# Summing x's squares on GpSimd for ten tiles of a two-layer streaming encoder

## The edit

For the four "f1" tiles of both layers and the "p1" tiles 0 and 1 of layer 1, ScalarE writes the squares in f32: chunk 0 into the buffer that holds the reciprocal root later, chunks 1 to 6 into two slots by turns. GpSimd adds chunks 1 to 6 to the first in f32 and writes the last sum in bf16. Chunk 7's squares are written in bf16 as before. TensorE then multiplies the ones with two tiles, the sum and chunk 7's squares. To add beside the right units, GpSimd's program now follows the numbered units too, and issues each weight load at the unit that releases its slot; the load behind the mixer's last gate unit moves into that walk.

```diff
@@ -389,6 +389,16 @@
             at = (16 + 2 * kc, 2 * (kc - 16), 2 * kc)[0 if kc < 16 else 1 if kc < 24 else 2]
             return view(M, (at + tl) * K1, K1, BF16)
 
+        def summed_x(nl, what, t):
+
+            return what == "f1" or nl > 0 and t < 2
+
+        def x_sum_bf(t):
+            return sqx[:, 4 + t % 2, :]
+
+        def x_last_sq(t):
+            return sqx[:, 6 + t % 2, :]
+
         def x_of(l, what, t):
 
             if what == "mix" and t >= 2:
@@ -433,6 +443,7 @@
         sc_ready = Sig(sem("sc_ready"))
         sqy_ready = Sig(sem("sqy_ready"))
         sqx_ready = Sig(sem("sqx_ready"))
+        xsum_ready = Sig(sem("xsum_ready"))
         sqf_ready = Sig(sem("sqf_ready"))
         rstd_ready = Sig(sem("rstd_ready"))
         h_ready = Sig(sem("h_ready"))
@@ -468,7 +479,7 @@
         sqy_read = Sig(sem("sqy_read"))
 
         sigs = x_in + [s for pair in x_start for s in pair] + x_out + vec_in + wpool_in + ring_in + mod_in + last_start_in + [
-            cons_in, c_in, wf_in, sc_ready, sqy_ready, sqx_ready, sqf_ready, sum_ready, rstd_ready, h_ready,
+            cons_in, c_in, wf_in, sc_ready, sqy_ready, sqx_ready, xsum_ready, sqf_ready, sum_ready, rstd_ready, h_ready,
             softplus_ready, sums_ready, att_ready, relu_ready, const_ready, mod_ready, column_ready, xr_ready, h0_ready, yr_ready, x_ready, bias_ready,
             div_ready, conv_ready, mean_ready, term_ready, merged_ready, a_ready, vones_ready, masked_ready, qzero_ready, qhalf_ready, half_ready, wzero_ready,
             win_ready, sqy_read]
@@ -550,6 +561,12 @@
 
             def x_stats(nl, what, t):
                 out, full = open_bank(("st", nl, what, t), 6 if what == "p1" else 7)
+                if summed_x(nl, what, t):
+                    e.wait_ge(xsum_ready.sem, xsum_ready[nl, what, t, KD - 2])
+                    e.matmul(out[:], lhsT=ones_bf[:], rhs=x_sum_bf(t), start=True, stop=False)
+                    e.wait_ge(sqx_ready.sem, sqx_ready[nl, what, t, KD - 1])
+                    e.matmul(out[:], lhsT=ones_bf[:], rhs=x_last_sq(t), start=False, stop=True).then_inc(full, 1)
+                    return
                 for k in range(KD):
                     e.wait_ge(sqx_ready.sem, sqx_ready[nl, what, t, k])
                     mm = e.matmul(out[:], lhsT=ones_bf[:], rhs=sqx[:, k, :], start=k == 0, stop=k == KD - 1)
@@ -878,7 +895,23 @@
                     e.wait_ge(x_ready.sem, x_ready[nl - 1, "ff", t, k])
                 elif k % 4 == 0:
                     e.wait_ge(x_start[t][k // 4].sem, x_start[t][k // 4][0])
-                e.activation(out=sqx[:, k, :], in_=src[:, k, :], func=AF.Square).then_inc(
+                dst = sqx[:, k, :]
+                if summed_x(nl, what, t):
+                    if k == 0:
+                        if t >= 2:
+                            e.wait_ge(xr_ready.sem, xr_ready[nl, what, t - 2, KD - 1])
+                        elif what == "f1":
+                            e.wait_ge(xr_ready.sem, xr_ready[nl, "p1", t + 2, KD - 1])
+                        else:
+                            e.wait_ge(xr_ready.sem, xr_ready[nl - 1, "f1", t + 2, KD - 1])
+                        dst = rx[:, t % 2, :]
+                    elif k == KD - 1:
+                        dst = x_last_sq(t)
+                    else:
+                        if k > 2:
+                            e.wait_ge(xsum_ready.sem, xsum_ready[nl, what, t, k - 2])
+                        dst = late_products[:, k % 2, :]
+                e.activation(out=dst, in_=src[:, k, :], func=AF.Square).then_inc(
                     sqx_ready.sem, sqx_ready.mark((nl, what, t, k)))
 
             def square_y(l, what, t, k):
@@ -1695,8 +1728,41 @@
                     for i in mods_beside(l, u):
                         if i % 4 == 3 and i // 4 + 2 < len(GATE_MODS[l]):
                             mod_weights(first_of[l] + i // 4 + 2)
-                    if u % NT == NT - 1:
+                    if u % NT == NT - 1 and u < KD * NT - 1:
                         next_weights()
+
+            def add_square(nl, what, t, k):
+
+                if not summed_x(nl, what, t) or k == 0 or k == KD - 1:
+                    return
+                acc = rx[:, t % 2, :]
+                e.wait_ge(sqx_ready.sem, sqx_ready[nl, what, t, k])
+                if k > 1:
+                    e.wait_ge(xsum_ready.sem, xsum_ready[nl, what, t, k - 1])
+                e.tensor_tensor(out=x_sum_bf(t) if k == KD - 2 else acc, in0=acc, in1=late_products[:, k % 2, :],
+                                op=ALU.add).then_inc(xsum_ready.sem, xsum_ready.mark((nl, what, t, k)))
+
+            def group_of(l, u):
+
+                if u < U_F1[0]:
+                    if U_GATE <= u < U_OUT:
+                        t, b = late_gate_of(u)
+                        return "b", l, KD - 1, t, b
+                    return ("y", l) + out_of(u)
+                hf = 0 if u < U_F1[1] else 1
+                if u < U_F2[hf]:
+                    return "f1", l, hf, u - U_F1[hf]
+                return ("y2", l, hf) + ff2_order(l, hf)[u - U_F2[hf]]
+
+            def stretch(l, units):
+
+                _, sqx_at, _, _, _, _ = tables(l)
+                end = RING_NO[("q", l + 1)] + 1 if l < DEPTH - 1 else len(RING_ORDER)
+                for u in units:
+                    if loaded[0] < end and last_group(RING_ORDER[loaded[0] - RING]) == group_of(l, u):
+                        next_weights()
+                    for what, t, k in chunks_at(sqx_at, u):
+                        add_square(layer_of(what, l), what, t, k)
 
             def windows(l, c, t):
 
@@ -1817,9 +1883,8 @@
             for l in range(DEPTH):
                 attention(l)
                 gates(l)
-                end = RING_NO[("q", l + 1)] + 1 if l < DEPTH - 1 else len(RING_ORDER)
-                while loaded[0] < end:
-                    next_weights()
+                last = l == DEPTH - 1
+                stretch(l, range(0, U_LAST if last else U_QKV[0]))
                 if l < DEPTH - 1:
                     value_ones(l + 1)
                     query_zeros(l + 1)
```

## The program it belongs to

```python
def rmsnorm(x, g):
    xf = x.astype(jnp.float32)
    y = xf * lax.rsqrt(jnp.mean(xf * xf, axis=-1, keepdims=True) + RMS_EPS)
    return (y * g.astype(jnp.float32)).astype(x.dtype)

def hybrid_layer(x, c, ...):
    mod = jax.nn.silu(c) @ w_ada + b_ada
    shift_m, scale_m, gate_m, shift_f, scale_f, gate_f = jnp.split(mod, 6, axis=-1)
    h = rmsnorm(x, g_mix_pre) * (1.0 + scale_m[:, None]) + shift_m[:, None]
    z = h @ w_in
    ...   # attention, pooling and convolution branches, merged by sigmoid gates
    y = merged @ w_out
    x = x + gate_m[:, None] * rmsnorm(y, g_mix_post)
    h2 = rmsnorm(x, g_ff_pre) * (1.0 + scale_f[:, None]) + shift_f[:, None]
    y2 = jnp.square(jax.nn.relu(h2 @ w_ff1)) @ w_ff2
    return x + gate_f[:, None] * rmsnorm(y2, g_ff_post)
```

## Baseline

| what | before |
|---|---|
| time, median of 3 runs | 2105.85 us |
| time of the profiled execution | 2107.04 us |
| span of its slowest core (core 4) | 2105.5 us |
| TensorE busy | 2027.7 us, 96% |
| VectorE busy | 1153.9 us, 55% |
| ScalarE busy | 1044.3 us, 50% |
| GpSimd busy | 249.6 us, 12% |
| granted TensorE clock of the cores | 0.996 to 0.997 |
| TensorE's share of the chain that ended last | 87% |

### Its profile

How to read it: one execution, slowest core, us unless ns; L and a number is a source line. 1 busy time by engine, 2 the same in 40 slices (tenths; PEclk the granted TensorE clock), 3 DMA queues, 4 the chain that set the end, 5 groups by cost and what they waited for, 6 DMA issues and landing times.

```text
span 2105.5 us, 31737 instructions; the slowest of 8 cores (2099.8 to 2105.5 us)
## 1 busy us (share of the span) xinstructions
PE 2027.7 (96%) x9954; PEld 940.4 (45%) x9954; DVE 1153.9 (55%) x1673; ACT 1044.3 (50%) x1799; POOL 249.6 (12%) x472
## 2 busy tenths in 40 slices
PE   2989999999999999999998999999999999999997
PEld 1444444444444444444444444444444444444445
DVE  1467866877578400751047777666657762045215
ACT  2779994222486411552137899822237762133212
POOL 5032241000000000000021223300000000000000
PEclk9999999999999999999999999999999999999999
DMA  9403004565355444484431201243543554448443
GB/s 178 127 2 61 8 14 77 98 116 100 101 140 141 81 80 78 104 199 81 71 90 41 44 19 21 43 88 63 94 125 98 123 116 69 76 95 225 76 69 96
DMA packets 28751, 185.84 MB, mean 88 GB/s; under 512 B 4016, under 2 KB 6192, under 8 KB 10032
## 3 DMA queue, kind: packets, MB, share of 16 engines
q0 software_dynamic: 19216, 130.13, 34.2%
q1 hardware_dynamic: 9376, 53.69, 7.2%
HBM read 282.47 MB, written 25.17 MB: 146 GB/s over the span
## 4 chain that ended last, share of the span: by engine, by line
PE 87%; DVE 4%; DMA 3%; issue 2%; ACT 2%; POOL 1%; DVEq 0%; ACTq 0%; POOLq 0%; SPq 0%
PE ps L771 21%; PE ps L782 20%; PE ps L730 15%; PE ps L691 5%; PE ps L706 5%; PE ps L644 5%; PE ps L745 5%; PE ps L760 4%; PE ps L634 3%; DMA X<-xT 2%; PE ps L610 2%; DVE xr L1400 1%; PE ps L555 1%; PE ps L589 1%; DMA X<-c 0%
## 5 line engine op out<-in xcount | busy, mean ns | idle before, releaser
L771 PE MATMUL ps<-H,ring 128*128 128x512 bf16 x2048 | 446.6, 379 | 0.0
L782 PE MATMUL ps<-M,ring 128*128 128x512 bf16 x1952 | 422.9, 379 | 0.0
L1020 ACT ACTIVATE X<-ps,bias_sb 128x512 bf16<-128x512 f32 (+3 forms) x640 | 360.8, 631 | 29.8 <-PE ps L691 25.4
L730 PE MATMUL ps<-H,ring 128*128 128x512 bf16 x1536 | 362.9, 379 | 2.5 <-ACT Y L1107 2.4
L771 PEld LDWEIGHTS ps<-H,ring 128*128 128x128 bf16 x2048 | 200.2, 98 | 241.8
L782 PEld LDWEIGHTS ps<-M,ring 128*128 128x128 bf16 x1952 | 190.9, 98 | 230.4
L1107 ACT ACTIVATE Y<-ps 128x512 f32<-128x512 f32 x192 | 114.0, 597 | 296.3 <-PE ps L730 296.2
L730 PEld LDWEIGHTS ps<-H,ring 128*128 128x128 bf16 x1536 | 149.9, 98 | 183.5 <-issue 2.9
L975 ACT ACTIVATE Y<-ps 128x512 f32<-128x512 f32 x97 | 57.6, 594 | 345.1 <-PE ps L782 345.1
L706 PE MATMUL ps<-X,M 128*128 128x512 bf16 (+3 forms) x640 | 221.8, 348 | 4.2 <-POOL X L1774 4.1
L1672 POOL DMA_DIRECT2D ring<-w_tiles x94 | 50.2, 535 | 1153.6 <-PE ps L771 440.2
(11 more groups left out here) (165 smaller groups left out, 2242.0 us busy)
## 6 DMA issues: line engine op xcount, KB each, us to landing
ring<-w_tiles POOLq DMA_DIRECT2D x94, 1024.0 KB, 8.2
X<-w_ada POOLq DMA_DIRECT2D x20, 1024.0 KB, 9.5
xmix<-M SPq DMA_DIRECT2D x4, 2048.0 KB, 10.1
xff<-X SPq DMA_DIRECT2D x4, 2048.0 KB, 7.9
X<-xmix SPq DMA_DIRECT2D x4, 2048.0 KB, 13.0
Y<-xT POOLq DMA_DIRECT2D x4, 1024.0 KB, 31.3
X<-xT SPq DMA_DIRECT2D x2, 2048.0 KB, 11.7
M<-xT SPq DMA_DIRECT2D x2, 2048.0 KB, 8.3
```

The source lines that it names most:

```text
L730: mm = e.matmul(out[:], lhsT=k8(s)[:, k, b * 128:(b + 1) * 128], rhs=H[:, t, k, :], start=k == 0, stop=k == KD - 1)
L771: mm = e.matmul(out[:], lhsT=k8(s)[:, k, cc * 128:(cc + 1) * 128], rhs=H[:, hf * 2 + tl, k, :], start=k == 0, stop=k == KD - 1)
L782: mm = e.matmul(out[:], lhsT=k32(s)[:, kc, :], rhs=aT(kc, tl), start=kc == 0, stop=kc == 31)
L1020: e.activation(out=PT[:, n % 8, off:TT], in_=ps[n % 3][:, off:TT], func=AF.Exp, bias=bias_sb[:, g, h, j:j + 1], scale=0.125).then_inc(bank ...
```

## Timing with the edit

Change in run time: +1.9%.

| what | before | after |
|---|---|---|
| time, median | 2105.85 us | 2146.51 us |
| ratio of after to before | | 1.0189, 95% interval 1.0175 to 1.0204 |
| span of the profiled execution | 2105.5 us (core 4) | 2144.8 us (core 5) |
| granted TensorE clock | 0.996 to 0.997 | 0.985 to 0.987 |
| VectorE busy | 1153.9 us | 1207.2 us |

The kernel became slower by 1.9%, about 41 us, where 13 us less was forecast. Times are compared among executions in which neither half of the chip's cores was slowed.

What follows compares the result with a forecast made beforehand. The prediction took TensorE as the bound: 2105.85 us, less 13.0 for matmuls saved, plus 0.5 for the additions and later weight loads (taken as 0 to 1), is about 2093 us, range 2089 to 2104.

Steps and rivals of the forecast that it cites:

- 60 additions, about 64 us, off the path, since GpSimd is idle: Six f32 additions a tile on GpSimd, 1.06 us each, hidden in its 1153.6 us idle ahead of its weight loads.
- an addition has about two units, 3.5 us, and needs 0.62 for the square and 1.06 for itself: Squares come every 0.75 to 1 unit of 1.73 us; ScalarE's square k waits only for addition k - 2.
- TensorE doesn't wait here, so all 13.0 us come off: At ten norm tiles' statistics, six fewer matmuls save 1.30 us each, 13.0 us in all, wholly off the span.
- The opposite case: GpSimd slows VectorE, or late additions hold ScalarE; TensorE waits 1.06 us for each of 60: 2157 us; over 2% slower: 0.03.
- Two matmuls did take the place of eight: x's statistics in ten norm tiles take two matmuls for eight, at 0.216 us each: 1.30 us less a tile.
- the order of the weight loads: GpSimd's loads, ordered with additions, may issue a microsecond or two later; three-slot ring covers it; all additions' effects 0 to 1 us.
- TensorE bounds these stretches: In the stages touched, TensorE is busy throughout, 141 matmuls in 30 us; VectorE and ScalarE at most 84% busy.

## Afterwards

### Why the prediction was wrong

**The main cause.** The forecast was 2093 us, from 13.0 us of TensorE work saved and additions on GpSimd that cost nothing; the time was 2146.51. GpSimd's additions are not off the path: while one runs, VectorE operations with both inputs in SBUF are held to its end, 58 of them in the changed kernel, for 53.4 us in sum. With the additions replaced by fills that occupy GpSimd as long and only write, everything else as in the changed kernel, the time was 2098.61 us, beside 2105.71 for the kernel before. So the additions' reads cost 47.9 us, and the rest of the change gains 7.1.

**The step "60 additions, about 64 us, off the path, since GpSimd is idle".** This one failed. Idle time of GpSimd was read as free, but the price is paid by VectorE, which was 80 to 84% busy in the MLP's first projection: its busy time rose from 1153.9 to 1207.2 us with the same 1673 instructions, and it was back at 1154.3 us with the fills. VectorE's multiply of y with its root took 1.76 us beside an addition instead of 0.68. The multiply is followed by the residual, that by a square, the square by an addition, and that by the statistic, so TensorE waits. As the Trainium skill, page SBUF — State Buffer, section Who interferes with whom, puts it, a VectorE instruction with two SBUF inputs contends with a GpSimd instruction that reads SBUF, and not with one that only writes it. The traces agree in both halves: all 58 are held beside additions, and the multiply takes 0.68 to 0.69 us beside fills.

**The step "an addition has about two units, 3.5 us, and needs 0.62 for the square and 1.06 for itself".** The 1.06 us were too small: an addition took 1.43 us on average. The room was there for most of them all the same: 8 of the 60 additions started right behind the one before. GpSimd sat idle 0.83 to 2.39 us for the next square ahead of three additions in a row (from 577.79, 581.45 and 585.45 us), and the trace puts none of ScalarE's idle time down to a late addition. What the step left out is that the additions make the squares themselves late, by way of the held residuals, and that the sixth addition comes behind a late square.

**The step "TensorE doesn't wait here, so all 13.0 us come off".** It went by one tile whose eight matmuls had no wait ahead of them. Before the change, tile 0 of the MLP's norm already waited 0.85 us in each layer for its last square, and six matmuls less only make TensorE arrive earlier at the same square. Even without any hold, with the fills, the saving was 7.1 us and not 13.0: TensorE waited 4.9 us at the ten statistics against 1.7 before, and lost 3.3 us more to half clock.

**The opposite case.** The prediction did name it (GpSimd and VectorE slowing each other, TensorE waiting 1.06 us for each of 60 additions, 2157 us), but ended its range at 2104 us and gave "slower by over 2%" a chance of 0.03. The first of its two causes was the right one (the other, a late addition that holds ScalarE, doesn't show in the trace). That its time is only 10 us off is luck, since its sum is not what happened. TensorE waits 34.8 us at the ten statistics (22.2 for the sum, 12.6 for the last square), 33.1 more than before. And the clock falls behind the waits: the mean granted clock is 0.985 instead of 0.996, so the shortfall from full clock is 2144.8 x 0.015 = 32 us against 2105.5 x 0.004 = 8 us, 24 us more. 2105.5 - 13.0 + 33.1 + 24 = 2150 us against a span of 2144.8; of the 5 us too much, 3 are counted twice, as 6.3 us of the waits lie in stretches at half clock; the rest is not resolved.

**What bore out.** Two matmuls did take the place of eight, and the order of the weight loads cost nothing that shows: with the fills, which keep it, the kernel is faster than before. That TensorE bounds these stretches was right for the kernel before; it had no slack against a later VectorE. With additions that no statistic used, beside the kernel before, the time was 2124.58 us; with the changed kernel's statistics three units later it was 2127.91 us, because TensorE then waited 7.0 us for VectorE to free banks and 10.4 us for squares of y, for which it had not waited before. So the hold costs through every consumer of VectorE's work, 18.9 us even where no statistic needs the sum, and it costs over twice that, 47.9 us, when a sum on GpSimd is also awaited.

### What to carry to other kernels

An idle GpSimd isn't free for elementwise work that reads SBUF while VectorE is busy with operations on two SBUF tensors. Price such an operation at up to its own length on VectorE's path, in the stretch where it runs (here an addition of 1.43 us added 0.89 us to VectorE's work on average), and look whether VectorE has that slack and whether TensorE lives from its output one unit later. Before counting saved matmuls in front of a wait, look when the last operand arrives: only the part up to that moment is won.

### What the runs showed of the hardware

- The hold is not a sharing of speed. In the kernel after, each of the 58 VectorE operations with two SBUF inputs that started inside an addition ended 0.55 us behind it, whatever its form (multiply 0.68 us alone, multiply-add 0.75 us alone, f32 or bf16 out).
- A copy from PSUM wasn't held: one that started at 607.78 us, inside an addition that ran from 607.38 to 608.98, took 0.68 us.
- In the kernel after, no addition of two 128x512 f32 tiles took less than 1.25 us, while the pooling window's 128x525 addition, whose two inputs are shifted views of one tile, takes 1.06 us. That the two inputs come from one tile does not explain it by itself: a 64x513 addition of the pooling window, also of shifted views of one tile, takes 1.27 us, and the additions of a tile to itself took 1.03 to 1.56. Why wasn't tried.
- The clock fell to 0.50, the lower of its two levels, behind waits of 3.66 and 1.60 us close together and was back at 1.00 some 7 us later. Behind shorter waits it fell in one case of two: with the fills, tile 0 of the MLP's norm waited 1.61 and 0.46 us in both layers; in layer 0 the granted clock stayed at 1.00 and TensorE's next eight matmuls took the usual 1.89 us, in layer 1 it fell to 0.50 for 3.4 us and they took 3.01.
